# Sixteen of 36 loads of an adaptive-norm weight, and their products, move from the first block to the row products of a later feed-forward

### Which function is being tuned?

```python
def ada_params(cvec, w, b):                      # w_ada, b_ada
    m = jax.nn.silu(cvec) @ w + b
    return m.reshape(cvec.shape[0], N_ADA, 1, D_MODEL)

def half_ffn(h, shift, scale, gate, g_pre, g_post, w13, w2):
    u = modulate_2(rmsnorm_2(h, g_pre), shift, scale)
    return h + 0.5 * gate * rmsnorm_2(swiglu(u, w13, w2), g_post)
# parts 0 to 2: first half_ffn;  3 to 5: mixer (shift, scale, gate);  6 to 8: second half_ffn
```

### What was edited?

`w_ada`'s columns 0 to 5119 are still multiplied in the first block (two groups of eight units and one of four). Columns 5120 to 9215 (parts 5 to 8) are loaded in 16 loads during `fa`, two behind each of eight chunks of its row products, and multiplied there into PSUM banks 4 and 5, two units behind every second row-product step. The picks, the bias and the combined gains of these parts follow in `fa` too. The units left in the first block are spread anew (`FILL`, and one in place of two per step in the attention).

```diff
     MOD = [("mod", nb) for nb in range(3)]
-    ADA = [("ada", nb) for nb in range(5)]
-    TWO = ("ada", 4)
+    ADA = [("ada", nb) for nb in range(3)]
+    TWO = ("ada", 2)
+
+    FILL = (1, 1, 2, 2, 2, 2, 2)
 
...
                 if v == TWO:
-                    load(sp, (v, u), w[256 * u:256 * u + 256, 8192:9216].rearrange("(a p) n -> p a n", p=128), 2048, "p (a n) -> p a n", a=2)
+                    load(sp, (v, u), w[256 * u:256 * u + 256, 4096:5120].rearrange("(a p) n -> p a n", p=128), 2048, "p (a n) -> p a n", a=2)
                 else:
...
 
+    def late_columns(b, u):
+        w = I["w_ada_2"][0][128 * u:128 * u + 128, :]
+        return w[:, 6144:8192] if b else w[:, 5120:9216].rearrange("p (a n) -> p a n", n=1024)[:, 0:4:3, :]
+
+    def sp_late(sp, k):
+        b, u = divmod(k, 8)
+        if b:
+            load(sp, ("late", b, u), late_columns(b, u), 2048)
+        else:
+            load(sp, ("late", b, u), late_columns(b, u), 2048, "p (a n) -> p a n", a=2)
+
+    def late_bank(b):
+        return PB[5] if b else PB[4]
+
+    def late_units(pe, b):
+        for u in range(8):
+            pe.wait_ge(*landed(("late", b, u)))
+            for j in range(4):
+                e = pe.matmul(late_bank(b)[32 * j:32 * j + 32, :], cs_flat[:, 16 + 2 * u:48 + 2 * u],
+                              slot(("late", b, u))[:, 512 * j:512 * j + 512], start=u == 0, stop=u == 7)
+            e.then_inc(*P(("free", ("late", b, u)), *([("late_sum", b)] if u == 7 else [])))
+            yield
+
+    def pe_late_pick(pe, b):
+        pe.wait_ge(*at("late_raw", b))
+        for i in range(4):
+            e = pe.matmul(PB[6 + b][:, 8 * i:8 * i + 8].rearrange("p (j c) -> p j c", c=2), mraw[:, 128 * i:128 * i + 128],
+                          ident.rearrange("p (j c) -> p j c", j=4)[:, :, 0:2], start=True, stop=True)
+        e.then_inc(*P(("late_pick", b)))
+
+    def pe_late(pe):
+        pe.wait_ge(*at("glu", "fa", 9, 0))
+        pe.wait_ge(*at("glu", "fa", 9, 1))
+        for n, _ in enumerate(x for b in range(2) for x in late_units(pe, b)):
+            if n % 2:
+                yield
+            if n == 10:
+                pe_late_pick(pe, 0)
+        yield
+        pe_late_pick(pe, 1)
+        yield
+
+    def act_late(act, b):
+        act.wait_ge(*at("late_sum", b))
+        if b:
+            act.wait_ge(*at("late_pick", 0))
+        act.activation(mraw[:, :], late_bank(b)[:, :], ACT.Copy).then_inc(*A(("late_raw", b)))
+
+    def dve_late_out(dve, b):
+        dve.wait_ge(*at("late_pick", b))
+        for c, j0, nj in ((48, 0, 4),) if b else ((40, 0, 2), (64, 2, 2)):
+            dve.tensor_tensor(mcol2[:, c:c + 4 * nj, :].rearrange("p (j i) c -> p i j c", i=4),
+                              PB[6 + b][:, 0:32].rearrange("p (i j c) -> p i j c", i=4, c=2)[:, :, j0:j0 + nj, :],
+                              col("b_ada_2", c, 4 * nj).rearrange("p (j i) -> p i j", i=4)[:, :, :, None].to_broadcast([128, 4, nj, 2]),
+                              ALU.add).then_inc(*V(*([("late_out", b)] if c != 40 else [])))
+        dve.wait_ge(*at("late_out", b))
+        if b:
+            dve.scalar_tensor_tensor(AB2[:, 32:40], mcol2[:, 56:64, 0], 1.0, ng(4), ALU.add, ALU.mult).then_inc(*V())
+        else:
+            dve.tensor_tensor(AB2[:, 56:64], mcol2[:, 40:48, 0], ng(3), ALU.mult).then_inc(*V())
+            dve.scalar_tensor_tensor(AB2[:, 64:72], mcol2[:, 64:72, 0], 0.5, ng(5), ALU.mult, ALU.mult).then_inc(*V())
+
     xv = I["x"].rearrange("a (t p) d -> p (a t) d", p=128)
...
             if q:
-                steps(g2, 3)
+                steps(g2, FILL[q - 1])
         for n in range(8):
         for h in range(8):
-            steps(g2, 2)
+            steps(g2, 1)
         R.let_go("ws")
...
             if q:
-                steps(g2, 3)
+                steps(g2, FILL[q - 1])
             else:
...
             e.then_inc(*P(("used", 4 + q), *([("gm",)] if q == 3 else [])))
-            steps(g2, 3)
+            steps(g2, FILL[3 + q])
             if q in (1, 2):
...
         def values(t):
-            steps(g2, 2)
+            steps(g2, 1)
             if t == 0:
...
         dve.wait_ge(*at("mcol", TWO))
-        for i, (g, ch, which) in enumerate(((0, 1, 0), (0, 1, 1), (2, 4, 0), (2, 4, 1), (4, 7, 0))):
+        for i, (g, ch, which) in enumerate(((0, 1, 0), (0, 1, 1), (2, 4, 0), (2, 4, 1))):
             dve.scalar_tensor_tensor(AB2[:, 8 * i:8 * i + 8], mcol2[:, 8 * ch:8 * ch + 8, which], 1.0, ng(g), ALU.add, ALU.mult).then_inc(*V())
             dve.scalar_tensor_tensor(AB2[:, 40 + 8 * i:48 + 8 * i], mcol2[:, 8 * ch:8 * ch + 8, which], 0.5, ng(g), ALU.mult, ALU.mult).then_inc(*V())
-        dve.tensor_tensor(AB2[:, 56:64], mcol2[:, 40:48, 0], ng(3), ALU.mult).then_inc(*V())
-        dve.scalar_tensor_tensor(AB2[:, 64:72], mcol2[:, 64:72, 0], 0.5, ng(5), ALU.mult, ALU.mult).then_inc(*V(("ab_2",)))
 
...
 
+    LATE_AT = {23 + k // 2: (2 * (k // 2), 2 * (k // 2) + 1) for k in range(0, 16, 2)}
+
     def sp_half(sp, F):
             load_chunk(sp, c)
+            if F is fa:
+                for k in LATE_AT.get(c - F.s0, ()):
+                    sp_late(sp, k)
             if c == s_ffb + 4:
...
         pe_rows(pe, name, F.nt, 22, F.s0 + 22, [2 * i for i in range(F.nt)], lambda n: rb(n, T_), lambda i: 128 * i,
-                lambda n: [("lowR", name, n)], waits=lambda i, j: [("glu" if i else "silu", name, 10, j)])
+                lambda n: [("lowR", name, n)], waits=lambda i, j: [("glu" if i else "silu", name, 10, j)],
+                between=(lambda g=pe_late(pe): steps(g, 1)) if F is fa else None)
 
...
                 act_high_meta(act, "a3")
+            if F is fa and n in (9, 17):
+                act_late(act, n // 17)
         act_post2(act, name, list(range(4)))
...
                 dve_turn_meta(dve, "a3", 4)
+            if F is fa and n in (13, 20):
+                dve_late_out(dve, n // 20)
         dve_post2(dve, name, F.row(0), list(range(4)), F.products, [("rowed", F.rows[-1], 1)], [("free", "gr_" + name)])
```

### What did one profiled run look like?

One profiled execution on the slowest core, in us unless ns is written; L12 is line 12 of the kernel. 1 busy time (PEld: TensorE's weight loads), 2 busy tenths in 40 slices (PEclk: granted clock), 3 DMA queues, 4 the chain that ended last, 5 costly groups with the idle time before them and its releaser, 6 DMA issues.

```text
span 2324.5 us, 29725 instructions
## 1 busy us (share of the span) xinstructions
PE 1985.3 (85%) x12534; PEld 1352.5 (58%) x12534; DVE 956.0 (41%) x1625; ACT 733.2 (32%) x1196; POOL 42.6 (2%) x47
## 2 busy tenths in 40 slices
PE   6999767777887887877788799989999899999997
PEld 3646313432332433442345299868999899785786
DVE  3544222221221221122533354567664645653486
ACT  4323211110110111112111144455654554543365
POOL 0000000000000000000000000000000000000010
PEclk9999898999989999898899999999999999999999
DMA  9977999999999999999999955535345455250430
GB/s 389 416 305 266 408 407 410 417 413 413 413 414 414 416 414 411 415 413 408 410 411 410 404 191 182 168 102 179 103 150 171 161 181 182 88 209 18 145 118 19
DMA packets 210436, 672.10 MB, mean 289 GB/s; under 512 B 11504, under 2 KB 134512, under 8 KB 152192
## 3 DMA queue, kind: packets, MB, share of 16 engines
q1 hardware_dynamic: 210304, 670.21, 75.0%
HBM read 669.12 MB, written 1.05 MB: 288 GB/s over the span
## 4 chain that ended last, share of the span: by engine, by line
PE 49%; DMA 35%; DVE 10%; ACT 3%; issue 1%; SPq 0%; POOL 0%; DVEq 0%; ACTq 0%
DMA ring<-in_w 25%; PE pb L231 11%; PE pb L232 11%; PE pb L233 11%; DMA ring<-in_w_a 6%; DVE WB L329 3%; DMA ring<-in_w_in 3%; PE pb L1840 3%; PE pb L770 2%; PE pb L1865 2%; ACT WB L323 1%; DMA ring<-in_w_mod 1%; PE pb L3146 1%; PE pb L1039 1%; DVE big L3522 1%
## 5 line engine op out<-in xcount | busy, mean ns | idle before, releaser
L329 DVE TENSOR_TENSOR WB<-ring,WB 128x1024 fp32r<-128x1024 f32 (+3 forms) x370 | 426.4, 1194 | 514.2 <-ACT WB L323 513.8
L323 ACT ACTIVATE WB<-ring 128x1024 fp32r<-128x1024 f32 (+3 forms) x370 | 361.7, 1027 | 809.2 <-DMA ring<-in_w_a 457.6
L231 PE MATMUL pb<-HH,WB 128*128 128x256 f32 (+1 forms) x1680 | 497.3, 296 | 14.8 <-DVE WB L329 4.3
L232 PE MATMUL pb<-HL,WB 128*128 128x256 f32 (+1 forms) x1680 | 486.8, 290 | 0.0
L233 PE MATMUL pb<-HH,WB 128*128 128x256 f32 (+1 forms) x1680 | 486.4, 290 | 0.0
L1840 PE MATMUL pb<-ring,big 128*32 128x512 f32 x2048 | 297.7, 672 | 149.5 <-DMA ring<-in_w 134.2
L231 PEld LDWEIGHTS pb<-HH,WB 128*128 128x128 f32 x1680 | 333.7, 199 | 41.4 <-issue 22.9
L232 PEld LDWEIGHTS pb<-HL,WB 128*128 128x128 f32 x1680 | 333.5, 198 | 2.2 <-issue 2.1
L233 PEld LDWEIGHTS pb<-HH,WB 128*128 128x128 f32 x1680 | 333.0, 198 | 0.0
L1840 PEld LDWEIGHTS pb<-ring,big 128*32 128x32 f32 x2048 | 46.6, 114 | 364.2 <-DMA ring<-in_w 281.4
L1865 PE MATMUL pb<-ring,big 128*32 128x512 f32 x1024 | 160.7, 646 | 44.9 <-DMA ring<-in_w 36.3
(11 more groups left out here) (461 smaller groups left out, 1939.8 us busy)
## 6 DMA issues: line engine op xcount, KB each, us to landing
ring<-in_w SPq DMA_DIRECT2D x384, 1024.0 KB, 16.5
ring<-in_w_a SPq DMA_DIRECT2D x66, 1024.0 KB, 13.3
ring<-in_w_in SPq DMA_DIRECT2D x38, 1024.0 KB, 10.1
ring<-in_w_ada SPq DMA_DIRECT2D x36, 1024.0 KB, 9.9
ring<-in_w_b SPq DMA_DIRECT2D x33, 1024.0 KB, 5.0
ring<-in_w_mod SPq DMA_DIRECT2D x24, 1024.0 KB, 11.4
ring<-in_w_out SPq DMA_DIRECT2D x8, 1024.0 KB, 6.0
ring<-in_b_w_in SPq DMA_DIRECT2D x8, 1024.0 KB, 6.8
```

The costliest lines, as they stand in the source:

```text
L231: pe.matmul(o, l[0], r[0], start=start, stop=False)
L232: pe.matmul(o, l[0], r[1], start=False, stop=False)
L323: act.activation(WB[:, c % 2, 0, x:y], flat[:, x:y], ACT.Copy).then_inc(*A(("high", c, z)))
L329: dve.tensor_tensor(WB[:, c % 2, 1, x:y], flat[:, x:y], WB[:, c % 2, 0, x:y].bitcast(F32), ALU.subtract).then_inc(*V(("low", c, z), *([("f ...
```

### What were the times without the change?

| | |
|---|---|
| median of 3 runs | 2330.95 us (2325.32 to 2333.26) |
| profiled execution, span from first to last instruction | 2324.5 us |
| TensorE busy / its weight loads | 85% / 58% |
| VectorE / ScalarE busy | 41% / 32% |
| HBM read | 669 MB, mean 288 GB/s |
| granted TensorE clock, mean | 0.936 |
| the chain that ended last: TensorE / DMA / VectorE | 49% / 35% / 10% |

### What happened to the run time?

New time over old: 1.0047, so close to no change.

The changed kernel takes 2339.72 us (median of 7 runs, 2337.4 to 2345.89) against 2330.95 us before: a ratio of 1.0047, 95% interval 1.0035 to 1.0059. It is slower by about 9 us, and the range of the prediction holds it. The profiled execution spans 2338.4 us, 13.9 more than the one of before; single executions of either kernel differ by several us, so the traces tell where the time went and the medians how much. The one trace of the kernel before is of an execution about as short as its fastest (2324.5 us from first to last instruction; its seven times run from 2325.32 to 2335.7 us).

What follows compares the result with a forecast made beforehand. The prediction took TensorE, not the loads, to bound the early stage and `fa`'s row products. About 16 us gained early and 16 us lost late sum to 0: 2331 us, 8 in 10 between 2315 and 2342.

Steps and rivals of the forecast that it cites:

- the sum: Whole kernel: early gain of about 16 us against a late cost of 16 us, sum 0, so 2331 us.
- What bounds the first block: Early stage: TensorE ends the waits, so its work comes back, not the 40 us of sixteen 1 MiB loads.
- The early gain: First block: sixteen units less give 14.5 us, two picks 1.6; after 3 us off and 3 added, about 16 us.
- the 3 us that I took off for hiding behind VectorE and the softmax: Stretch at 80 to 97 us, chained through VectorE, and softmax, alternating with ScalarE and VectorE: 3 us less gain.
- The start of the experts: Ahead of the first expert: two units fewer in the ring let the expert loads start sooner, 3 us more gain.
- they pass a shift on nearly whole: Experts: they pass the early gain of about 16 us on whole, running at the pace of unchanged loads.
- The late cost: Row products of `fa`: sixteen units and two picks where TensorE is full at full clock, DMA half idle: plus 16 us.
- The way to a slower time: Softmax and projections hide 7 us of removed units, row products wait some 3 us for loads: 2341 us; slower 0.26.

### Why the time rose although the sum came to nothing

The kernel takes 2339.72 us in place of 2330.95, and the main cause is this: the late products cost some 16 us where they were put, but taking them from the first block gave back only about 5. With the late part left out, the kernel took 0.9977 of the time before (5 us less), where I had counted on 16. That 2339.72 lies inside my range of 2315 to 2342 us is luck in part: the range reached so far up for other reasons than the one that acted, as said below.

**What bounds the first block.** I had said that TensorE, not the loads, ends the waits there, so that the 40 us of DMA time of sixteen loads would not come back. That was right: in the attention the DMA share fell from 0.77 to 0.46 and the stage from 49.6 us only to 49.2, and the projections gave back about what their products take.

**The early gain: the step that failed.** I priced a removed unit at the 0.9 us that it takes in the chain of waits, everywhere. In the projections that held: seven units and a pick less, 7 us by my price, gave 6.4 us at full clock in the first trace of the changed kernel, and the 3 us that I took off for hiding behind VectorE and the softmax were not lost there. In the attention six units and a pick less gave 0.4 us in that trace, and one unit less in the softmax's scores ahead of it gave nothing. The kernel before with seven units less in scores and attention, a pick less, and one unit less ahead of the experts, took 1.0009 of its time (0.9999 to 1.0019), where my pricing gives some 7 us less. What comes in its place is TensorE's clock: the granted clock of the attention was 0.90 before, 0.69 with these units gone, and 0.74 or 0.65 in executions of the changed kernel, with the stage 49.2 us long at 0.74 and 55.2 at 0.65. TensorE's busy time times the clock is 34 us in each of these and 41 before: the work was in fact saved, and as much as the saving, or more, was lost by running at 1.2 GHz. In two traces that differ at this place by one unit alone, both kernels are at half clock during the first unit. Before the clock came back, TensorE had worked through two units without a gap, and the values step (65-column products) behind them took 2.00 us; with one unit it waited 0.50 us for ScalarE, the values step took 3.64, and the clock stayed at 1.2 GHz for some 17 us more.

How much the early part gives differs from one execution to the next with this clock: against the one trace of before, the experts began 7.6 us sooner in the first trace of the changed kernel, and 0.4 us sooner in its second. The 0.90 of before stands on that one trace, of an execution about as short as its fastest. The clock averaged over the whole span, on record for every run, points the same way: on one chip 0.930 as a mean over 17 runs of the kernel before, and 0.924 over 12 with the eight units gone.

The Trainium skill (TensorE: Matmul & The Clock Gate, What's actually happening) puts it as "the default state is throttled, and activity releases the throttle". The traces agree with its direction: the stage had 0.90 with thirteen units in it and 0.65 to 0.74 with seven. They do not show that work alone decides: with the seven multiplied twice it had 0.78.

It was not that ScalarE and VectorE pace the stage and hide TensorE's work at any clock: with all units of the changed kernel's attention multiplied twice, some 6.5 us more of products, the stage stayed at 54.8 us against 55.1 while the clock rose from 0.65 to 0.78, and over executions of one and the same first block its length went with the clock. That the clock would come back to 0.90 with that work restored did not hold, so the amount of work in the stage is not all that sets it; what else does is open. With one unit multiplied twice at the start, the values step behind it ran at full clock (2.00 us, against 3.65 behind a single unit), but the clock fell again some 7 us later, and the stage took 53.6 us at 0.67; the kernel took 1.0029 of the time before against 1.0041 to 1.0047, which is not clear of the noise.

**The start of the experts.** I had added 3 us of gain because fewer units stand in the ring ahead of the first expert's loads. Nothing of it shows: the part ahead of the experts has two units less, 1.9 us, and fell by 1.0 us, its clock from 0.87 to 0.84; in the second trace of the changed kernel it took 50.7 us, against 50.9 before. The experts took 1091.0 us against 1090.3. That they pass a shift on nearly whole was right: they began 7.6 us sooner and ended 6.9 sooner.

**The late cost.** I said 16 us, for sixteen units and two picks among row products that TensorE bounds at full clock. The traces show 19.0 us (70.4 to 89.4); the times with and without the late part give about 16, and 10 to 22 between the far ends of their intervals, so they do not tell 16 from 19. The units and picks are 16.6 us in the chain: eight pairs at 1.85, picks of 0.99 and 0.79. The other 2 us lie at the changes between the units' 32-column and the row products' 128-column weights, where the first matmul behind a pair takes 0.43 us in the chain in place of 0.23. A step takes 7.56 us with a pair of units of 1.85 us in it; the 5.71 left are 0.27 more than the 24 matmuls take without a break (0.2267 us apart in the kernel before, 5.44), eight times.

The Trainium skill (TensorEngine Tiling (Array Packing), Key Properties) says that a change of tiling mode drains TensorE; the 0.27 us a step fit that, and no run here takes the drain away by itself.

**The way to a slower time.** I had named 2341 us, with the projections and the softmax hiding 7 us of the removed units and the row products waiting 3 us for loads. The number came close, but neither reason did. The projections hid next to nothing; the softmax did give back none of its seven units, but through TensorE's clock, not by hiding them behind other engines. And with the late products fed from memory that was already on the chip, without the late loads, the row products' step stayed at 7.56 us and the stage at 89.5 us.

### What carries over to other kernels?

Filler work in a stage of short products and waits need not be worth its busy time: taken away here, it brought down TensorE's clock and gave back nothing, while the same work cost its full time where the engine was already full at full clock. Before moving such work, read busy time and granted clock of both stages: where the clock is under 1.0 and TensorE is the chain, added products can be free and removed ones worthless. Price each stage's units apart, and look at a second execution where the clock is mixed, since one trace may show either length.

### What did the runs show of the hardware?

- The same program ran one stage in 49.2 us at a granted clock of 0.74 and in 55.2 us at 0.65, in two executions, which may be of two chips; two further kernels with the same first block showed 55.1 us at 0.65.
- TensorE can be busy nine tenths of a stage (46.2 of 49.2 us, with single waits of 1.4 us at most) and still be at 1.2 GHz for a large part of it. Ahead of it the clock fell in, or at the end of, a run of eight matmuls with only eight rows, in the kernel before as in the others (3.90 us for the run where the clock held to its end, up to 4.84 where it did not). The kernel with all units doubled is the exception: there the clock held through that run and the two units behind it (1.92 us), and fell behind a wait of 2.91 us.
- Sixteen loads more in a stage that was 0.36 full of DMA cost nothing beside the products that came with them: with and without these loads the step was 7.56 us, at DMA shares of 1.01 and 0.43 from 1480 to 1500 us.
